# Linear attention's later levels: a masked copy into the accumulator in place of a mask product and an addition

### Which function is being tuned?

```python
def _gla_chunked(q, k, v, log_g):
    ...
    def step(state, inp):
        qi, ki, vi, gi = inp
        b = jnp.cumsum(gi, axis=2)
        ...
        diff = b[:, :, :, None, :] - b[:, :, None, :, :]
        decay = jnp.exp(jnp.where(causal, diff, -jnp.inf))
        scores = jnp.einsum('bhid,bhjd,bhijd->bhij', qi, ki, decay)
        o = o_inter + jnp.einsum('bhij,bhjv->bhiv', scores, vi)
        ...
```

### What does the change do?

From the second collected level on, the mask product into `tmp` and the addition of `tmp` to `acc` become one `copy_predicated` (VectorE) from PSUM into `acc`, with the bits of the level's mask as the predicate. The first level is still a mask product, which writes all of `acc`. `tmp` and the semaphore `scores_done` go; the consumer of `acc` waits on `lev_taken`.

```diff
-        tmp = sb("tmp", AT_KONST1 + 512, [P, GLA_HEADS, P])
...
-                    mask = level_mask(i - 1).unsqueeze(1).to_broadcast([P, GLA_HEADS, P])
-                    dst = acc[:, t, :, :] if i == 1 else tmp[:, :, :]
-                    nc.vector.tensor_tensor(dst, sc, mask, ALU.mult).then_inc(lev_taken, 1)
+                    if i == 1:
+                        mask = level_mask(i - 1).unsqueeze(1).to_broadcast([P, GLA_HEADS, P])
+                        op = nc.vector.tensor_tensor(acc[:, t, :, :], sc, mask, ALU.mult)
+                    else:
+                        mask = level_mask(i - 1).bitcast(U32).unsqueeze(1).to_broadcast([P, GLA_HEADS, P])
+                        op = nc.vector.copy_predicated(acc[:, t, :, :], mask, sc)
+                    op.then_inc(lev_taken, 1)
                     v.wait_ge(lev_taken, n + 1)
-                    if i > 1:
-                        op = nc.vector.tensor_tensor(acc[:, t, :, :], acc[:, t, :, :], tmp[:, :, :], ALU.add)
-                        if i == len(LEVELS) + 1 and t == TT - 1:
-                            op.then_inc(scores_done, 1)
-                        else:
-                            step(op)
...
-            pe.wait_ge(scores_done, 1)
+            pe.wait_ge(lev_taken, 1 + (len(LEVELS) + 1) * TT)
```

More of the change, by code:

```diff
@@ L327, in build @@
         qk_decayed = sem("qk_decayed")
-        lev_ready, lev_taken, scores_done = sem("lev_ready"), sem("lev_taken"), sem("scores_done")
+        lev_ready, lev_taken = sem("lev_ready"), sem("lev_taken")
         go_ready, go_taken, gr_silu = sem("go_ready"), sem("go_taken"), sem("gr_silu")
```

### What did one profiled run look like?

The page is one execution under the profiler, slowest core; times in us unless marked ns, Lnnn a source line. Parts: engine busy times, 40 slices in busy tenths (PEclk is TensorE's granted clock), DMA queues, the critical chain, the costliest instruction groups (busy, mean ns, idle before and its releaser), DMA issues.

```text
span 2683.5 us, 47653 instructions
## 1 busy us (share of the span) xinstructions
PE 2583.3 (96%) x19446; PEld 2092.5 (78%) x19447; DVE 1514.1 (56%) x2711; ACT 900.1 (34%) x1400; POOL 36.7 (1%) x24
## 2 busy tenths in 40 slices
PE   7999999999999999999999978999999999999998
PEld 6999699999999969999988877955555555555554
DVE  5666666666766666666676776534444433434344
ACT  4344454443444445443454534411111111111111
POOL 0000000000000000000000110000000000000000
PEclk8999899999999989999999998999999999999999
DMA  9644544454445445544444224689999999999997
GB/s 267 232 180 166 200 179 185 165 186 175 166 179 186 165 192 220 189 165 175 180 185 165 95 95 165 245 344 424 430 430 430 430 430 430 431 430 430 430 430 301
DMA packets 70926, 704.62 MB, mean 263 GB/s; under 512 B 11063, under 2 KB 11319, under 8 KB 14343
## 3 DMA queue, kind: packets, MB, share of 16 engines
q1 hardware_dynamic: 65736, 695.11, 64.7%
q0 software_dynamic: 5088, 8.05, 1.4%
HBM read 699.43 MB, written 3.67 MB: 262 GB/s over the span
## 4 chain that ended last, share of the span: by engine, by line
PE 76%; DMA 13%; DVE 7%; ACT 3%; issue 1%; SPq 0%; DVEq 0%; ACTq 0%
PE ps L1665 15%; PE ps L1668 15%; PE ps L1669 15%; DMA slot<-in_experts 13%; PE ps L2178 9%; PE ps L2202 5%; PE ps L2158 4%; PE ps L2215 2%; DVE u_lo L1003 2%; PE ps L1696 1%; PE ps L1700 1%; PE ps L1699 1%; PE ps L2188 1%; ACT u_hi L563 1%; ACT hs L586 1%
## 5 line engine op out<-in xcount | busy, mean ns | idle before, releaser
L1003 DVE TENSOR_TENSOR u_lo<-ring,u_hi 128x1024 fp32r<-128x1024 f32 x500 | 615.8, 1237 | 446.9 <-ACT u_hi L563 444.1
L563 ACT ACTIVATE u_hi<-ring 128x1024 fp32r<-128x1024 f32 x498 | 524.0, 1057 | 686.0 <-PE ps L1665 641.3
L1665 PE MATMUL ps<-hs,u_hi 128*128 128x256 f32 x2408 | 694.5, 288 | 18.5 <-DVE hs L1029 16.7
L1668 PE MATMUL ps<-hs,u_hi 128*128 128x256 f32 x2408 | 687.5, 285 | 0.0
L1669 PE MATMUL ps<-hs,u_lo 128*128 128x256 f32 x2408 | 687.2, 285 | 0.0
L1665 PEld LDWEIGHTS ps<-hs,u_hi 128*128 128x128 f32 x2408 | 468.4, 195 | 30.1 <-issue 19.8
L1668 PEld LDWEIGHTS ps<-hs,u_hi 128*128 128x128 f32 x2408 | 468.8, 195 | 0.5
L1669 PEld LDWEIGHTS ps<-hs,u_lo 128*128 128x128 f32 x2408 | 468.4, 195 | 0.0
L2178 PE MATMUL ps<-slot,xg 128*64 128x256 f32 x4032 | 460.9, 380 | 6.1 <-DMA slot<-in_experts 6.0
L2178 PEld LDWEIGHTS ps<-slot,xg 128*64 128x64 f32 x4032 | 287.3, 137 | 212.1 <-issue 66.4
L2202 PE MATMUL ps<-slot,eact 128*64 128x512 f32 x1008 | 244.1, 605 | 0.0
(11 more groups left out here) (369 smaller groups left out, 3034.9 us busy)
## 6 DMA issues: line engine op xcount, KB each, us to landing
slot<-in_experts SPq DMA_DIRECT2D x248, 1536.0 KB, 18.8
ring<-in_stream SPq DMA_DIRECT2D x184, 1536.0 KB, 6.4
extra_in<-in_experts SPq DMA_DIRECT2D x4, 1024.0 KB, 11.7
slot<-in_experts SPq DMA_DIRECT2D x4, 1024.0 KB, 4.9
bias<-bias_rows POOLq DMA_DIRECT2D x2, 1280.0 KB, 11.4
konst<-in_konst POOLq DMA_DIRECT2D x1, 2272.0 KB, 14.4
extra_out<-in_experts SPq DMA_DIRECT2D x4, 512.0 KB, 9.4
slot<-in_experts SPq DMA_DIRECT2D x4, 512.0 KB, 15.1
```

What stands on the lines that cost most here:

```text
L563: nc.scalar.activation(u_hi[buffer_of(l, k)][:, :], raw_unit(l, k), ACT.Copy).then_inc(unit_hi, 1)
L1003: nc.vector.tensor_tensor(u_lo[b][:, :], raw_unit(l, kk), u_hi[b][:, :].bitcast(F32), ALU.subtract).then_inc(unit_lo, 1)
L1665: mm = mm_(dst, hi, x_hi, start=first, stop=False, skip_group_check=True)
L1668: mm_(dst, hi, x_lo, start=False, stop=False, skip_group_check=True)
```

### What were the times without the change?

| | before |
|---|---|
| median of 3 runs | 2684.32 us (2683.51 to 2686.07) |
| profiled execution, its time | 2685.36 us |
| span of the profile | 2683.5 us |
| busy: TensorE, VectorE, ScalarE, GpSimd | 2583.3, 1514.1, 900.1, 36.7 us |
| chain that ended last | PE 76%, DMA 13%, DVE 7%, ACT 3%, issue 1% |

### Did it help?

The edit hardly moved the run time (-0.17%).

The changed kernel takes 2680.89 us (median of 20 runs, 2678.67 to 2682.59), the kernel before 2684.29 (20 runs, 2682.31 to 2687.76); the ratio is 0.9983, 95% interval 0.9978 to 0.9989. It is faster, by 0.17% (0.11 to 0.22%). The ratio is an estimate over the runs and not the quotient of the two medians (0.9987): the medians differ by 3.40 us, the ratio stands for 4.6.

A forecast was written before the change was run, and what follows sets the result against it. The prediction took VectorE to set the pace between 1539 and 1588 us; 3.0 us saved in the loop and 2.1 behind it, together 5.1, took 2684.3 to 2679.2 us, range 2676.3 to 2681.8.

The forecast's parts named there:

- within 0.2%: Whole kernel: time stays within 0.2% of the kernel before, chance 0.54; faster by over 0.2% had 0.42, slower 0.04.
- VectorE paces the stretch: Between 1539 and 1588 us: VectorE's operations stand end to end and TensorE waits for `qd` and, at the end, `acc`.
- A masked copy costs what a mask product costs, 0.70 us: Level collection on VectorE: a predicated copy priced like the mask product, 0.70 us each, 1.41 for two.
- four passes of 0.70: Slower case: each copy takes 2.8 us, each turn grows about 1.4, the tail about 8, kernel near 2698 us.
- In the loop only 0.75 us per turn are gained, 3.0 in all: Four later loop turns: the stall by GpSimd's `kd` moves from second addition to `qd`; 4 x 0.75 = 3.0 us saved.
- Behind the loop 2.1 us, because TensorE then sets the end: Tail behind the loop: VectorE with six copies waits for TensorE's last level, ending near 1586.05, 2.1 us saved.
- If the query product starts ahead of the key product, up to 2 us more per turn are freed: Loop turns: a copy short enough for `qd` to start before `kd` frees up to 2 us more per turn.
- All that is behind starts 5.1 us earlier: Behind the stretch: TensorE and the transfers should start 5.1 us earlier, giving 2684.3 - 5.1 = 2679.2 us.

### Why the prediction came out as it did

The kernel became faster by 3.4 us of 2684.3 (ratio 0.9983, 0.9978 to 0.9989), because VectorE, which sets the pace while the levels' scores are collected, has one operation less on 14 tiles. In the trace that stretch is 5.26 us shorter. The prediction was 2679.2 us with a range of 2676.3 to 2681.8 and most weight on "within 0.2%"; the measured 2680.89 lies inside. The range holds the time with or without what was given back further on, so this says little about the last of its steps. Below, the loop part runs from the first level's mask product on VectorE to the start of TensorE's last product of decayed queries and keys, and the tail from there to the first product with the values; a turn runs from the collecting of one level to that of the next. Step by step:

- *VectorE paces the stretch.* Right. With copies for the levels collected inside the loop alone, the loop part went from 40.32 to 37.29 us while the tail stayed at 8.63; with copies everywhere they are 37.32 and 6.36.
- *A masked copy costs what a mask product costs, 0.70 us.* Nearly: 0.73 us median over 14 copies, 0.69 for the product. The predicate and the untouched elements cost no second pass, which was the way to a slower kernel (four passes of 0.70).
- *In the loop only 0.75 us per turn are gained, 3.0 in all, since GpSimd's hold-up moves to the query product.* Right in mechanism and size: 3.00 us, with the query product at 3.2 instead of 1.22 us. The hold-up did not only move, it grew from 1.38 us on the second addition (2.07 instead of 0.69) to 1.96 on the query product. That GpSimd's key product is the cause was shown by taking it away: with it on VectorE, the kernel with copies has turns of 7.30 us and the one with additions 8.65, so the same change is then worth 1.35 us per turn.
- *Behind the loop 2.1 us, because TensorE then sets the end.* Right, 2.26 us, of which 0.3 come from TensorE's level products there, 5.38 instead of 5.68 us long. Two additions put back there lengthened the tail by 0.07 us, although they take 1.38.
- *If the query product starts ahead of the key product, up to 2 us more per turn are freed.* Wrong. With GpSimd's key product held until the query product was done, the latter fell to 1.23 us, but the two subtractions that make the weights' low parts behind it grew from 2.35 to 4.53, and the turn took 8.36 us instead of 8.13. The hold-up is paid by the next operation with two inputs in SBUF.
- *All that is behind starts 5.1 us earlier.* This is the step that failed in part. The experts' first gather of tokens on TensorE, some 150 us behind the stretch, took 5.14 and 5.28 us in two profiles of the kernel before and 6.77 after the change, at a mean granted clock of 0.52 of full speed instead of 0.70. 5.26 gained less 1.56 given back (6.77 against the mean of the two) is 3.70, near the 3.40 of the medians. The gather was longer, 6.2 to 7.1 us, in all six profiles of altered kernels. That it goes with the shift of the work ahead is what these eight profiles suggest; no run was made to show it. In three of the six, TensorE lost a further 1.5 to 3.1 us at a low clock on the way from the first product with the values to the gather, so where the clock falls differs from kernel to kernel or from execution to execution. The times cannot decide it: the ratio stands for 4.6 us, and its interval, 3.0 to 5.9, holds the 3.70 and the full 5.26.

The Trainium skill, page "SBUF — State Buffer", section "SBUF: two separate sides", says that VectorE with two SBUF inputs and GpSimd reading SBUF exclude each other, for the whole instruction, and that whoever starts first has it. The traces agree: GpSimd's key product `kd` took 2.41 us where it started 0.2 to 0.3 us ahead of VectorE's query product `qd` (`qd` then 3.2 to 3.3), and 3.40 where `qd` started 0.05 us ahead of it (`qd` then 1.23). Operations with PSUM as one of their inputs were not held up: a mask product that lay wholly beside `kd` took 0.69 us, and two copies beside it, where `kd` came behind `qd`, 1.48.

### What carries over to other kernels?

An operation taken from the pacing engine is worth its length only up to the next wait. If its length was partly a hold-up by another engine, look for the next operation that the same engine will hold up: here two additions per turn, 0.69 and 2.07 us long, were worth 0.75. A predicated copy from PSUM under a 0/1 mask replaces a mask product and an addition wherever the masks do not overlap and the target was written once before. Where VectorE's instructions with two SBUF inputs pace a stretch, work given to GpSimd beside them is not free: with the key product moved to VectorE, 1.22 us more on that engine saved some 2 us of hold-up per turn. The stretch from VectorE's first differences to the first product with the values became 7.35 us shorter than with the copies alone, and the medians, each taken against the kernel before in its own measurement, say 9.2 (12.55, from 4 runs, against 3.40).

### What did the runs show of the hardware that was not expected?

Which engine comes first hardly matters for the hold-up: moving GpSimd's key product from before the query product to behind it left VectorE with 2.0 to 2.2 us to pay in either order. In the kernel before, where a mask product with an input in PSUM filled part of that time, it lost 1.38 us. And a stretch that became shorter on VectorE came with a lower granted clock of TensorE some 150 us later: the experts' first gather ran at 0.70 and 0.69 of full speed in the two profiles of the kernel before and at 0.52 after the change, on the same 33 records; of the two levels, 2.4 and 1.2 GHz, it had mostly the lower one. In the 3.3 us ahead of the gather TensorE was busy for 1.72 us in the first profile of before and in that of after alike, at a granted clock of 1.00. Whether the fall comes from the earlier start was not shown.
